# Short convolution and sums of squares moved from TensorE to the elementwise engines, with matmuls of constants in TensorE's waits

## The diff under test

The 3-tap convolution leaves TensorE: ScalarE scales by the last tap, VectorE adds the other two, and GpSimd multiplies by the gate. For every RMS norm but the first, GpSimd adds the squares of four channel blocks, and TensorE sums over channels with 2 matmuls in place of 8. `fill` puts matmuls of constants into a bank that is free at the time: three times 8 around the first norm, 16 and 18 in each layer's first tile, 18 between the layers. The casts are issued in pieces of one block instead of two, at most 8 at a time, at other places; loads and stores of x go in halves; the load of the second tile of x no longer waits for the third block of weights. In the first stage the norm of the next tile is begun earlier in the tile. The diff, cut to its core:

```diff
-A_AFTER = [6, 7, 8, 9, 11, 12, 13, 14, 16, 18]
-CB_AFTER = 17
+A_AFTER = [6, 7, 8, 10, 11, 12, 14, 15, 16, 18]
...
-            sp.wait_ge(s_resA[2], 16)
...
+                if n >= NCAST:
+                    pool.wait_ge(s_cast[n % NCAST], 16 * (n // NCAST))
+                pool.dma_start(out=dst, in_=src).then_inc(s_cast[n % NCAST], 16)
...
+            def add_squares(kind, n, hf):
+
+                k = SQ0[kind, n] + 4 * hf
+                m = 6 * (SUM[kind, n] - 1) + 3 * hf
+                a = var_t if kind == "n1" and n < NT else tmp[hf]
+                if kind == "n2" and hf == 0:
+
+                    l, i = n // NT, n % NT
+                    pool.wait_ge(s_s, 8 * NT if l == 1 else 4 * (NT + (i - 1 if i > 1 else 0)))
+                for c in (1, 2, 3):
+                    pool.wait_ge(s_sq, k + c + 1)
+                    if m + c > 1:
+                        pool.wait_ge(s_add, m + c - 1)
+                    nc.gpsimd.tensor_tensor(out=a[:] if c < 3 else sq[:, 3, :], in0=sq[:, 0, :] if c == 1 else a[:],
+                                            in1=sq[:, c, :], op=ALU.add).then_inc(s_add, 1)
...
-            PACE = [0, 0, 2, 2, 5, 8, 11, 13, 14]
+            FIRST = [(), (2, 2, 1), (1, 0, 0), (2, 2, 2), (2, 2, 1), (2, 2, 1), (2, 2, 1), (1, 1, 1)]
+
+            BESIDE = [(1, 4, 7, 10, 13, 16, 19), (0, 2, 4, 8, 12, 16, 20)] + [(2, 6, 10, 14, 18)] * 6
+            begun = itertools.count()
...
+            def short_gate(gA, j):
+
+                pool.wait_ge(s_c2, 8 * gA + 2 * j + 2)
+                pool.wait_ge(s_gb, 4 * gA + j // 2 * 2 + 2)
+                i = gA % NT
+                nc.gpsimd.tensor_tensor(out=sT[:, j, i * T:(i + 1) * T], in0=tmp[j][:], in1=gbt[:, j % 2, :],
+                                        op=ALU.mult).then_inc(s_s, 1)
...
+                for j in range(4):
+                    short_gate(i - 1, j)
                 pool.wait_ge(s_ain, 20 * i)
-                for pc in first[PACE[i]:PACE[i + 1]]:
-                    cast(*pc)
+                for k in range(3):
+                    if k > 0 and i + 1 < NT:
+                        add_squares("n1", i + 1, k - 1)
+                    for _ in range(FIRST[i][k]):
+                        cast(next(begun))
+                    if i == 2:
+                        load_taps(0, k)
...
+                        if l == 0 and i > 0:
+                            for u in (8, 9):
+                                if j == A_AFTER[u] + 1:
+                                    short_gate(NT + i - 1, 2 * u - 16)
+                                    short_gate(NT + i - 1, 2 * u - 15)
+                        if l == 0 and j in BESIDE[i]:
+                            if p > 0:
+                                pool.wait_ge(s_up, 2 * p)
+                            cast(next(begun))
...
+                        add_squares("n2", g + 1, 0)
+                        add_squares("n2", g + 1, 1)
+                    if g == 0:
+                        cast(next(begun))
+                    add_squares("n1", NT + g, 0)
+                    if g == 0:
+                        cast(next(begun))
                     if i + 2 < NT:
                         for j in range(4):
                             ln_scale(g + 2, j)
+                    add_squares("n1", NT + g, 1)
...
+            def fill(bank, n):
+
+                for _ in range(n):
+                    nc.tensor.matmul(ps[:, bank, :], lhsT=ones1024[:], rhs=ones512[:].unsqueeze(1).to_broadcast([128, 4, 128]),
+                                     start=True, stop=True)
...
+                if kind == "n1" and n == 0:
+                    for c in range(4):
+                        pe.wait_ge(s_sq, 4 * hf + c + 1)
+                        mm = nc.tensor.matmul(ps[:, bank, :], lhsT=ones1024[:], rhs=sq[:, c, :], start=hf == 0 and c == 0,
+                                              stop=hf == 1 and c == 3)
+                    mm.then_inc(s_st, 1)
+                    return
+                pe.wait_ge(s_add, 6 * SUM[kind, n] + 3 * hf - 3)
+                nc.tensor.matmul(ps[:, bank, :], lhsT=ones1024[:], rhs=sq[:, 3, :], start=hf == 0,
+                                 stop=hf == 1).then_inc(s_st, 1)
...
-            def short_conv(gA, j0):
-                l, i = gA // NT, gA % NT
-                if l == 0:
-                    pe.wait_ge(s_resB, 16)
-                    W = resB
-                else:
-                    W = slot("B", 1, i, 0)
-                b = pair(gA, 9 + j0)
-
-                if b == 4 and NT <= gA < 2 * NT - 1:
-                    pe.wait_ge(s_gb, 4 * gA + j0 + 2)
-                elif j0 == 0:
-                    pe.wait_ge(s_cx, 4 * gA + 3)
-                else:
-                    pe.wait_ge(s_gb, 4 * gA + 2)
-                for j in (j0, j0 + 1):
-                    pe.wait_ge(s_cx, 4 * gA + j + 1)
-                    for kt in range(3):
-                        mm = nc.tensor.matmul(ps[:, b + j % 2, :], lhsT=W[:, (j * 3 + kt) * 128:(j * 3 + kt + 1) * 128],
-                                              rhs=cx[:, j, kt:kt + T], start=kt == 0, stop=kt == 2)
-                    mm.then_inc(s_cvb, 1)
...
+                    pe.wait_ge(s_var, g + 1)
+                    fill(7, 16)
...
-                    if oc >= 3:
-                        stat("n2", g, oc - 3)
+                stat("n2", g, 0)
...
-            for c in range(NCH):
-                stat("n1", 0, c)
+            fill(6, 8)
+            stat("n1", 0, 0)
+            fill(6, 8)
+            stat("n1", 0, 1)
+            fill(6, 8)
             for i in range(NT):
                 for u in range(10):
                     inproj(i, u)
-                    first = 2 if i > 0 else 5
-                    if first <= u <= first + 3 and i + 1 < NT:
-                        stat("n1", i + 1, 2 * (u - first))
-                        stat("n1", i + 1, 2 * (u - first) + 1)
-                    if u == 8:
-                        short_conv(i, 0)
-                short_conv(i, 2)
+                    if u == (3 if i > 0 else 5) and i + 1 < NT:
+                        stat("n1", i + 1, 0)
+                    if u == (5 if i > 0 else 7) and i + 1 < NT:
+                        stat("n1", i + 1, 1)
             for l in range(L):
                 long_conv(l)
                 ln_stats(l * NT)
                 outproj(l * NT)
-                for c in (5, 6, 7):
-                    stat("n2", l * NT, c)
+                stat("n2", l * NT, 1)
+                fill(7, 18)
                 for i in range(NT):
                     g = l * NT + i
                     gA = NT + i - 1
                     for j in range(NF):
                         up_pair(g, j)
                         if i > 0 and j == 0:
-                            stat("n1", NT + g - 1, 6)
-                            stat("n1", NT + g - 1, 7)
+                            stat("n1", NT + g - 1, 1)
                         if l == 0 and i > 0:
                             for u in range(10):
                                 if A_AFTER[u] == j:
                                     inproj(gA, u)
-                            if j == CB_AFTER:
-                                short_conv(gA, 0)
-                            if j == CB_AFTER + 2:
-                                short_conv(gA, 2)
                         if j == 10 and i == 0:
                             ln_stats(g + 1)
                     if i + 1 < NT:
@@ -777,20 +813,16 @@
                     for oc in range(NCH):
                         down(g, oc)
                         if oc == 0 and i + 1 < NT:
-                            for c in (5, 6, 7):
-                                stat("n2", g + 1, c)
+                            stat("n2", g + 1, 1)
                         if oc == 1 and i + 2 < NT:
                             ln_stats(g + 2)
-                        if oc >= 2:
-                            stat("n1", NT + g, oc - 2)
-                stat("n1", NT + l * NT + NT - 1, 6)
-                stat("n1", NT + l * NT + NT - 1, 7)
+                        if oc == 6:
+                            stat("n1", NT + g, 0)
+                stat("n1", NT + l * NT + NT - 1, 1)
                 if l == 0:
+                    fill(6, 18)
...
+            def first_short(gA, j):
+
+                act.wait_ge(s_cx, 4 * gA + j + 1)
+                nc.scalar.activation(out=tmp[j][:], in_=cx[:, j, 2:2 + T], func=AF.Identity,
+                                     scale=pcol(gA // NT * PL + P_CBW + 3 * j + 2)).then_inc(s_c1, 1)
...
-                else:
-                    dve.wait_ge(s_gb, 4 * gA + 2 * u - 14)
-                    for j in (2 * u - 16, 2 * u - 15):
-                        dve.wait_ge(s_cvb, 4 * gA + j + 1)
-                        nc.vector.tensor_tensor(out=sT[:, j, i * T:(i + 1) * T], in0=ps[:, pair(gA, 9 + j // 2 * 2) + j % 2, :], in1=gbt[:, j % 2, :],
-                                                op=ALU.mult).then_inc(s_s, 1)
```

(168 more changed lines are left out.)

133 lines of the change are left out of this document (62 added, 71 removed).

## The computation

```python
BATCH, SEQ, D_MODEL, DEPTH, D_FF = 8, 4096, 1024, 2, 2816   # D_CONF = D_SC = 512
CONF_KERNEL, SC_KERNEL, FFN_KERNEL = 31, 3, 3

def rmsnorm(x, g):
    y = x * lax.rsqrt(jnp.mean(x * x, axis=-1, keepdims=True) + EPS)
    return y * g

def token_mixer(h, w_in, b_in, conv_a_w, conv_a_b, ln_a_g, ln_a_b, conv_b_w, w_out):
    u = jnp.einsum("bsd,de->bse", h, w_in) + b_in
    a_val, a_gate, g_b, g_c, v_sc = jnp.split(u, [512, 1024, 1536, 2048], axis=-1)
    a = a_val * jax.nn.sigmoid(a_gate)
    a = causal_dwconv(a, conv_a_w) + conv_a_b          # 31 taps
    a = jax.nn.silu(layernorm(a, ln_a_g, ln_a_b))
    s = g_b * causal_dwconv(g_c * v_sc, conv_b_w)      # 3 taps: the short convolution
    return jnp.einsum("bse,ed->bsd", jnp.concatenate([a, s], axis=-1), w_out)

def conv_ffn(h, w_up, conv_f_w, w_down):
    u = causal_dwconv(jnp.einsum("bsd,df->bsf", h, w_up), conv_f_w)
    gate, val = jnp.split(u, 2, axis=-1)
    return jnp.einsum("bsf,fd->bsd", jax.nn.silu(gate) * val, w_down)

for l in range(DEPTH):
    x = x + token_mixer(rmsnorm(x, mix_norm_g[l]), ...)
    x = x + conv_ffn(rmsnorm(x, ffn_norm_g[l]), w_up[l], conv_f_w[l], w_down[l])
return rmsnorm(x, final_norm_g)
```

## Where the time went without the edit

| | us |
|---|---|
| median of 3 runs | 2992.69 (2983.39 to 2993.08) |
| the profiled execution's own time | 3011.27 |
| its span, core 7, the slowest | 3010.2 |
| spans of the 8 cores | 2970.6 to 3010.2 |
| TensorE (PE) busy | 2837.6 (94% of the span), 13188 matmuls |
| VectorE (DVE) busy | 1888.7 (63%) |
| ScalarE (ACT) busy | 1330.5 (44%) |
| GpSimd (POOL) busy | 704.3 (23%) |

### Profiler output for the unedited kernel

How to read it: one execution, slowest core, us unless ns; L and a number is a source line. 1 busy time by engine, 2 the same in 40 slices (tenths; PEclk the granted TensorE clock), 3 DMA queues, 4 the chain that set the end, 5 groups by cost and what they waited for, 6 DMA issues and landing times.

```text
span 3010.2 us, 44078 instructions; the slowest of 8 cores (2970.6 to 3010.2 us)
## 1 busy us (share of the span) xinstructions
PE 2837.6 (94%) x13188; PEld 1274.8 (42%) x13188; DVE 1888.7 (63%) x2712; ACT 1330.5 (44%) x2683; POOL 704.3 (23%) x912
## 2 busy tenths in 40 slices
PE   5999968999999999999989998799999999999998
PEld 2444433434444444444434444344444444444443
DVE  3666656575756657675664745676666758576664
ACT  2444445443444434444433433564454545454442
POOL 0000013231322213132221310142232314132231
PEclk8999979999999999999999999899999999999999
DMA  7679668585675748566574546244554646464643
GB/s 161 101 111 133 102 128 169 163 213 163 173 215 153 209 152 226 168 175 210 159 195 153 197 156 183 71 158 145 194 189 148 198 146 207 137 212 144 200 166 119
DMA packets 122324, 496.68 MB, mean 165 GB/s; under 512 B 11776, under 2 KB 11904, under 8 KB 120320
## 3 DMA queue, kind: packets, MB, share of 16 engines
q1 hardware_dynamic: 102752, 378.77, 39.3%
q0 software_dynamic: 19344, 115.09, 20.1%
HBM read 514.51 MB, written 77.99 MB: 197 GB/s over the span
## 4 chain that ended last, share of the span: by engine, by line
PE 77%; DMA 11%; DVE 5%; issue 4%; ACT 2%; POOL 0%; SPq 0%; DVEq 0%; ACTq 0%; POOLq 0%
PE ps L711 29%; PE ps L728 20%; PE ps L609 16%; PE ps L671 7%; DMA big<-sA 4%; DMA big<-sU 3%; PE ps L542 2%; DVE big L1130 2%; DMA big<-sO 2%; DMA xb<-xT 2%; PE ps L631 1%; DVE xb L1025 1%; DMA big<-tw 1%; ACT big L882 1%; DVE h L1025 1%
## 5 line engine op out<-in xcount | busy, mean ns | idle before, releaser
L711 PE MATMUL ps<-h,big 128*128 128x512 bf16 x5632 | 1260.0, 382 | 54.7 <-DMA big<-sU 24.6
L1130 DVE SCALAR_TENSOR_TENSOR big<-ps,prm_sb,big 128x511 f32<-128x511 f32 (+1 forms) x1408 | 967.8, 744 | 351.9 <-ACT big L882 350.7
L711 PEld LDWEIGHTS ps<-h,big 128*128 128x128 bf16 x5632 | 548.8, 98 | 748.0 <-issue 108.4
L609 PE MATMUL ps<-h,big 128*128 128x512 bf16 x2560 | 595.7, 387 | 37.4 <-DVE h L1025 17.2
L728 PE MATMUL ps<-big 128*128 128x512 bf16 x2816 | 628.4, 379 | 2.5 <-POOL big L449 2.5
L882 ACT ACTIVATE big<-ps,prm_sb 128x512 f32<-128x512 f32 x704 | 477.7, 684 | 1.2
L449 POOL TENSOR_TENSOR big<-big 128x512 bf16<-128x512 f32 x352 | 461.6, 1313 | 16.1 <-ACT big L887 15.6
L728 PEld LDWEIGHTS ps<-big 128*128 128x128 bf16 x2816 | 275.5, 98 | 335.5 <-issue 4.0
L609 PEld LDWEIGHTS ps<-h,big 128*128 128x128 bf16 x2560 | 253.3, 99 | 362.6 <-issue 77.4
L480 POOL TENSOR_TENSOR big<-big,fx 128x4 f32<-128x4 f32 x352 | 110.0, 312 | 1257.1 <-DVE big L1130 1256.9
L881 ACT ACTIVATE hal<-ps 128x2 f32<-128x2 f32 x704 | 121.0, 172 | 591.3 <-PE ps L711 535.2
(11 more groups left out here) (77 smaller groups left out, 1308.3 us busy)
## 6 DMA issues: line engine op xcount, KB each, us to landing
big<-sU SPq DMA_DIRECT2D x352, 512.0 KB, 3.9
big<-sD SPq DMA_DIRECT2D x128, 704.0 KB, 4.2
big<-sA SPq DMA_DIRECT2D x80, 512.0 KB, 6.4
big<-sO SPq DMA_DIRECT2D x64, 512.0 KB, 4.5
sU<-wU POOLq DMA_DIRECT2D x22, 1024.0 KB, 16.6
xb<-xT SPq DMA_DIRECT2D x9, 2048.0 KB, 30.8
xM<-xb POOLq DMA_DIRECT2D x8, 2048.0 KB, 12.6
xb<-xM POOLq DMA_DIRECT2D x8, 2048.0 KB, 11.6
```

The lines of the kernel that those rows point to most:

```text
L609: mm = nc.tensor.matmul(ps[:, b + s, :], lhsT=W[:, c, s * 128:(s + 1) * 128], rhs=hb[:, c, :], start=c == 0, stop=c == NCH - 1)
L711: mm = nc.tensor.matmul(ps[:, j % 2 * 2 + s, :], lhsT=W[:, c, s * 128:(s + 1) * 128], rhs=h[1][:, c, :], start=c == 0, stop=c == NCH - 1)
L1130: nc.vector.scalar_tensor_tensor(out=a[:, s, 2 - k:T], in0=ps[:, b + s, 0:T - 2 + k], scalar=pcol(l * PL + P_CFW + 6 * j + 3 * s + k), in1 ...
```

## Expected

The prediction took TensorE to bound the kernel in the steady stretches. From 2993 us it took 97 for work removed and 8 for the clock, and added 8 for late sums and casts: near 2896 us, range 2862 to 2945.

## Timing with the edit

Change in run time: -3.2%.

The changed kernel takes 0.9679 of the time of before (95% interval 0.9637 to 0.9721), 96 us less than 2993. Runs in which one die showed a lower clock are left out of this ratio; the undisturbed ones took 2893.13 and 2894.36 us.

What follows compares the result with a forecast made beforehand.

Steps and rivals of the forecast that it cites:

- the work taken off TensorE: 192 short-convolution matmuls (46.8 us) and 234 of the 320 summing squares (50 us) leave TensorE: 97 us gained.
- a clock held up by the matmuls of constants: 110 added matmuls stand where TensorE waits anyway, priced at nothing; the granted clock they may hold up gains some 8 us.
- late sums: Each norm's last sum now comes by ScalarE and GpSimd before TensorE; with casts holding up GpSimd, 8 us lost in all.
- casts that hold GpSimd up: Weight casts that hold GpSimd up, priced together with sums that come late at 8 us lost in all.
- Both have room: GpSimd takes 390 us more on top of 704, VectorE 48 us more; both were said to have room.
- The way to the other side: GpSimd delivers each of 39 sums 3 us late while TensorE waits: 117 us lost, about 3013 us; chance of slower 0.04.

## Afterwards

### Why the prediction was right

The prediction's sum was: 97 us off for the work taken off TensorE, 8 off for a clock held up by the matmuls of constants, 8 on for late sums and for casts that hold GpSimd up. The time of 2896 us was right: measured is 0.9679 of 2993, 2897. The main cause, the work taken off TensorE, was right too: with as many matmuls put back the kernel lost 82 of its 96 us. The smaller terms were wrong, and so is part of the first; that their errors cancel to 1 us is luck.

**The main cause: 426 matmuls off an engine that is full.** The prediction took 0.214 us from a full stretch and 97 us in all. With as many matmuls of constants put back into the changed kernel the time rose from 0.9679 to 0.9952 of before, 82 us, some 14 either way by the two intervals. The term was 15 us too high. Six of these come from a mixed price: the short convolution's 192 matmuls went in at their group's busy time, 46.8 us or 0.244 each, which counts a short burst to the end of its last matmul (379 ns each, overlapping); at 0.214 they are 41, and the whole is 91. The other 9 lie within the 14.

**The matmuls of constants: no gain.** 8 us were forecast for a clock held up. Without the constants the kernel takes 0.9676 of before, with them 0.9679. They do raise the granted clock behind the long convolution (0.91 against 0.72 from 400 to 430 us), but in the first 40 us it is lower with them (0.83 against 1.00). TensorE is busy 21 us longer with them (2766.5 against 2745.5), and by the end of layer 1's long convolution the profiled core is only 1.6 us ahead. The step from a higher clock to a shorter time failed: the constants fill waits, and what little of the stretch behind them went faster hardly shows at the end. One of these waits was also misread: the 14 idle us from 400 to 430 us lie not between the layers but in layer 0's first tile, and in the kernel before most of them were one wait of 10.2 us for the output projection's weights, which is gone in the changed kernel.

**The casts: a gain, where the prediction saw a cost.** It counted casts that hold GpSimd up among 8 us of losses. In the kernel before, TensorE waited 27 to 51 us, by core, for transfers of weights. With nothing but the new casts put into that kernel it took 0.9908 of its time, 28 us less, and with the old casts put back into the changed kernel 21 us were lost. The trace of before had this: TensorE's waits for transfers of weights (sU, sA and sO) stood at 51 us on the slowest core, and the diff changed the size, number and place of the very casts that write those tensors. Which of these changes did it is open.

**The first stage: the loss that was not foreseen.** The prediction asked whether the sums would come late, and checked VectorE and GpSimd by their free time: "Both have room." The sums came nearly in time, 12.2 us of waits in four places. What came late was the next tile's normalised input, 33.4 us of waits against 17.2 before (from 80 to 320 us 19.7 against 4.3). In this stage VectorE's writes of it stood beside GpSimd's new product and took 1082 ns instead of 745; with the product held until they were done, the kernel took 0.9609 of before, 21 us less than the changed kernel. So what the first stage gained from 18 fewer matmuls a tile it lost again: in 80:320 TensorE did 966 matmuls, at 162 a tile 5.96 tiles, and before 1074, at 180 a tile 5.97. With the product held it did 1050, 6.5 tiles, at a granted clock of 1.00 instead of 0.97. Over the whole kernel VectorE became busier by 104 us where 48 were forecast; 34 of the rest are the longer writes (209.1 us against 175.1).

The Trainium skill's page "SBUF — State Buffer", section "Who interferes with whom", states this rule: a VectorE instruction with two inputs in SBUF contends with a GpSimd instruction that reads SBUF, and one with at most one such input does not, outside VectorE's 2-port modes. The trace agrees on both counts: the input's write (x and the norm, both in SBUF) went from 745 to 1082 ns beside GpSimd's product, and its longest from 753 to 1723; the feed-forward taps, with one input in PSUM, kept a mean of 744 ns and a longest of 902 (909 before) in a kernel in which GpSimd's busy time rose from 704 to 1099 us.

**The way to the other side** of the prediction, a slower kernel, was 39 sums each 3 us late, 117 us. The wait for GpSimd's sums is 12.2 us, the longest single one 3.2, and with the first norm's squares it is 17.4 where the kernel before waited 27.7 for squares. GpSimd's additions take 1.16 us, less than the 1.31 assumed, and start while the residuals still come in, so only the last stands behind the last square.

**The sum again, in measured terms:** work off TensorE -82, casts -21 to -28, constants 0, the product beside VectorE's writes +21. That makes -82 to -89. Some 7 to 14 us of the 96 are not told apart, which is no more than the terms are uncertain by. The earlier load of the second tile, the loads and stores of x in halves, the new places of layer 1's input projection and the earlier norms of the first stage were not tried alone.

### What to carry to other kernels

When work goes from a full engine to two that have room, ask which instructions of those two will run beside each other, and where they read: busy shares of 69% and 38% after the change do not show that one slowed the other at the very place that TensorE waits for. Read a diff against the list of waits and not only against its subject: here about a quarter of the gain (21 to 28 of 96 us) came from casts in a new form, whose tensors that list had already named. A higher granted clock is not yet a shorter time: here 110 matmuls of constants raised it from 0.72 to 0.91 in one stretch and were worth nothing; whether they pay in front of a longer stretch no run shows.

### What the runs showed of the hardware that was not expected

The same VectorE operation, two inputs in SBUF, took 745 ns in the mean with GpSimd's product held back and 1082 beside it, up to 1723, while the feed-forward's taps, with an input in PSUM, did not change (744 ns). Holding the product moved the cost rather than ending it: other operations of VectorE with two inputs in SBUF, the taps of the short convolution, went from 746 to 835 ns, and the kernel was still 21 us faster, since TensorE waited less. Small waits went with a lower clock as well: in 80:320 TensorE's waits for its input were 19.7 us in 18 pieces, the longest 1.8 us, and the granted clock of the stretch was 0.97; with the product held the waits were 10.8 us in 17 pieces, the longest 1.3, and it was 1.00 (each on its kernel's slowest core).
